# Scan of the RWKV mixer: level products of two heads in one whole-array matmul, and the 4x4 blocks' inverse as (1+A)(1+A^2)

## What was changed

The level-0 refinement from blocks of 2 to blocks of 4 is replaced: with A the part of the triangular matrix inside 4x4 blocks, its inverse is (1+A)(1+A^2), made of one squaring, two VectorE operations and two products. For levels 1 to 4 the products of a pair's two heads become one 128x128 by 64 matmul, whose weights are both heads' blocks with zeros elsewhere, made by VectorE with `pairmask`. ScalarE's `units` and VectorE's `first_level` are gone.

```diff
@@ -995,7 +995,7 @@
     q1, q2, k1, k2 = (qk[:, n] for n in range(4))
     with ExitStack() as mem:
         sb = lambda n, s=(P, G, NCC, CH), d=F32: mem.enter_context(nc.sbuf_tensor("sc_" + n, list(s), d))
-        AA, BD = sb("AA", (P, 2, G, 2, NCC, CH)), sb("BD", (P, 2, G, 2, NCC, CH))
+        AA, AB0, BD = sb("AA", (P, 2, G, NCC, CH)), sb("AB0", (P, G, NCC, 2, CH)), sb("BD", (P, 2, G, 2, NCC, CH))
...
         lmask = sb("lmask", (P, 1 + LEVELS, 2, G, CH), mybir.dt.uint8)
+        AB = [AB0, sb("AB1", (P, G, NCC, 2, CH))]
+        pairmask = sb("pairmask", (P, G, 2, CH))
+        XB, IB = sb("XB"), sb("IB")
+        fourmask = sb("fourmask", (P, 2, G, CH))
+        assert nc.sbuf_base <= K.base + HEADS_AT
...
@@ -1099,26 +1105,29 @@
                     pe.wait_ge(kT_set[g], 2 * (i + 1))
                     yield from products(g, i, k2, 3, bd_done[g])
 
+                def squared(g, i):
+
+                    pe.wait_ge(ib_set[g], i + 1)
+                    if i:
+                        pe.wait_ge(m_set[g], (LEVELS - 1) * i)
+                        pe.wait_ge(x_set[g], LEVELS * i)
+                    yield from heads(region(g, 0), m_done[g], (at(XB, g), at(AA[:, i % 2], g)))
+
+                def opened_fours(g, i):
+                    pe.wait_ge(square_set[g], i + 1)
+                    if i:
+                        pe.wait_ge(s_set[g], 2 * i - 1)
+                    beside(heads(region(g, 3), x_done[g], (at(M, g), at(IB, g)), o=1), heads(region(g, 1), x_done[g], (at(IB, g), at(M, g))))
+
                 def level(g, i, l):
-                    if l == 0:
-                        pe.wait_ge(ae_set[g], 2 * i + 1)
-                        pe.wait_ge(x0_set[g], i + 1)
-                        if i:
-                            pe.wait_ge(m_set[g], LEVELS * i)
-                            pe.wait_ge(x_set[g], LEVELS * i)
-                    else:
-                        pe.wait_ge(x_set[g], LEVELS * i + l)
-                    X = at(XX[:, i % 2, :, 0], g)
-                    if l == 0:
-                        yield from heads(region(g, 1), t_done[g], (X, unit), o=1)
-                    yield from heads(region(g, 0), m_done[g], (at(AA[:, i % 2, :, 1], g), X), o=1)
+                    pe.wait_ge(x_set[g], LEVELS * i + l)
+                    for c in range(NCC):
+                        last = nc.tensor.matmul(region(g, 0)[:, c, :], AB[i % 2][:, g, c].rearrange("p j k -> p (j k)"), XX[:, i % 2, g, 0, c, :],
+                                                start=True, stop=True)
+                    last.then_inc(m_done[g], 1)
 
                 def refine(g, i, l):
-                    pe.wait_ge(m_set[g], LEVELS * i + l + 1)
-                    if l == 0:
-                        pe.wait_ge(t_set[g], i + 1)
-                        if i:
-                            pe.wait_ge(s_set[g], 2 * i - 1)
+                    pe.wait_ge(m_set[g], (LEVELS - 1) * i + l)
                     XT = at(XX[:, i % 2, :, 1], g)
                     turned = heads(region(g, 3), x_done[g], (at(M, g), XT), k=1, o=1)
                     if l == LEVELS - 1:
@@ -1162,11 +1171,11 @@
                         beside(step(g, 0))
                 pe.wait_ge(state_ready, 1 + G)
                 for g in range(G):
-                    beside(level(g, 0, 0))
+                    beside(squared(g, 0))
                 for i in range(N):
                     ahead = i + 1 < N
                     for g in range(G):
-                        refine(g, i, 0)
+                        opened_fours(g, i)
                     for g in range(G):
                         if ahead:
                             beside(weigh_state(g, i), turned_keys(g, i + 1))
@@ -1175,28 +1184,22 @@
                     for l in range(1, LEVELS):
                         if ahead and l > 1:
                             beside(steps[l - 1](0, i + 1))
-                        beside(level(0, i, l))
+                        for g in range(G):
+                            level(g, i, l)
                         if ahead and l > 1:
-                            beside(level(1, i, l), steps[l - 1](1, i + 1))
-                        else:
-                            beside(level(1, i, l))
+                            beside(steps[l - 1](1, i + 1))
                         for g in range(G):
                             refine(g, i, l)
                     for g in range(G):
                         beside(solve(g, i))
                     for g in range(G):
                         if i + 1 < N:
-                            beside(finish(g, i), level(g, i + 1, 0))
+                            beside(finish(g, i), squared(g, i + 1))
                         else:
                             beside(finish(g, i))
 
             @block.scalar
             def _(act):
-                def units(g, i):
-                    if i >= 2:
-                        act.wait_ge(u_done[g], i - 1)
-                    nc.scalar.copy(XX[:, i % 2, g, 0], eye[:].unsqueeze(1).to_broadcast([P, NCC, CH])).then_inc(eye_set[g], 1)
-
                 def turned_keys(g, i):
                     act.wait_ge(kT_done[g], i + 1)
                     if i >= 2:
@@ -1205,24 +1208,13 @@
                         nc.scalar.activation(buf[:, i % 2, g], region(g, 6 + k), ACT.Copy, scale=scale).then_inc(kT_set[g], 1)
 
                 def opened(g, i, l):
-                    if l == 0:
-                        act.wait_ge(t_done[g], i + 1)
                     act.wait_ge(m_done[g], LEVELS * i + l + 1)
-                    if l:
-                        act.wait_ge(x_done[g], refined_by(i, l - 1))
-                    elif i:
-                        act.wait_ge(x_done[g], refined_by(i - 1, LEVELS - 1))
+                    act.wait_ge(x_done[g], refined_by(i, l - 1))
                     nc.scalar.copy(M[:, g], region(g, 0)).then_inc(m_set[g], 1)
-                    if l == 0:
-                        nc.scalar.copy(XX[:, i % 2, g, 1], region(g, 1)).then_inc(t_set[g], 1)
 
                 act.wait_ge(const_in, 16 * parts.LOADS)
                 for g in range(G):
-                    units(g, 0)
-                for g in range(G):
                     turned_keys(g, 0)
-                for g in range(G):
-                    opened(g, 0, 0)
                 for i in range(N):
                     for g in range(G):
                         act.wait_ge(w_done[g], i + 1)
@@ -1237,16 +1229,12 @@
                         for g in range(G):
                             if l == 1 and i + 1 < N:
                                 turned_keys(g, i + 1)
-                            elif l == 2 and i + 1 < N:
-                                units(g, i + 1)
                     for g in range(G):
                         act.wait_ge(u_done[g], i + 1)
                         if i:
                             act.wait_ge(s_done[g], i)
                         nc.scalar.copy(U[:, g], region(g, 6)).then_inc(u_set[g], 1)
                     for g in range(G):
-                        if i + 1 < N:
-                            opened(g, i + 1, 0)
                         act.wait_ge(s_done[g], i + 1)
                         nc.scalar.copy(q2[:, g, :, cols(g, i)], region(g, 5)).then_inc(y_set[g], 1)
 
@@ -1259,49 +1247,59 @@
                     dve.wait_ge(va_done[g], i + 1)
                     if i >= 2:
                         dve.wait_ge(s_done[g], i - 1)
-                        dve.wait_ge(x0_set[g], i - 1)
                     Vx.tensor_copy(V[i % 2][:, g], region(g, 5)).then_inc(va_set[g], 1)
-                    Vx.tensor_tensor(AA[:, i % 2, g, 0], region(g, 4), mask(0, g), ALU.mult).then_inc(va_set[g], 1)
+                    Vx.tensor_tensor(AA[:, i % 2, g], region(g, 4), fourmask[:, 0, g].unsqueeze(1).to_broadcast([P, NCC, CH]), ALU.mult).then_inc(va_set[g], 1)
 
                 def first_products(g, i):
                     dve.wait_ge(ae_done[g], i + 1)
-                    Vx.tensor_tensor(AA[:, i % 2, g, 1], region(g, 4), mask(1, g), ALU.mult).then_inc(ae_set[g], 1)
+                    Vx.tensor_tensor(AB[i % 2][:, g], region(g, 4).unsqueeze(2).to_broadcast([P, NCC, 2, CH]),
+                                     pairmask[:, g].unsqueeze(1).to_broadcast([P, NCC, 2, CH]), ALU.mult).then_inc(ae_set[g], 1)
+                    Vx.tensor_tensor(XB[:, g], region(g, 4), fourmask[:, 1, g].unsqueeze(1).to_broadcast([P, NCC, CH]), ALU.mult).then_inc(xb_set[g], 1)
                     Vx.tensor_tensor(ET[:, i % 2, g], region(g, 5), mask(4, g), ALU.mult).then_inc(ae_set[g], 1)
+                    dve.wait_ge(xb_set[g], i + 1)
+                    Vx.tensor_tensor(IB[:, g], XB[:, g], eye[:].unsqueeze(1).to_broadcast([P, NCC, CH]), ALU.add).then_inc(ib_set[g], 1)
 
                 def second_products(g, i):
                     dve.wait_ge(bd_done[g], i + 1)
                     Vx.tensor_tensor(BD[:, i % 2, g], ps[:, g, 3], smask[:, 2:4, g].unsqueeze(2).to_broadcast([P, 2, NCC, CH]),
```

(40 more changed lines are left out.)

## What the kernel has to compute

```python
def rwkv_scan(r, w, kh, ka, kt, v, s0, reverse):
    def step(s, inp):
        r_t, w_t, kh_t, ka_t, kt_t, v_t = inp
        s = (s * w_t[:, :, None, :]
             - jnp.einsum('bhvk,bhk->bhv', s, kh_t)[..., None] * ka_t[:, :, None, :]
             + v_t[..., None] * kt_t[:, :, None, :])
        return s, jnp.einsum('bhvk,bhk->bhv', s, r_t)
    ...
    y, s_fin = ...  # 8 heads of 64, forward and backward, 128 context and 512 latent tokens
```

## Baseline

| | |
|---|---|
| time, median of 3 runs (lowest, highest) | 4170.06 us (4169.2, 4170.9) |
| span of the profiled execution | 4167.8 us |
| TensorE busy, whole span | 3026.0 us (73%), 25020 instructions |
| VectorE, ScalarE busy, whole span | 2744.5 us (66%), 1600.3 us (38%) |
| stretch 400 to 630 us, in the scan: TensorE busy | 185.21 of 230.00 us |
| same stretch: VectorE, ScalarE busy | 106.30 us, 67.87 us |
| granted TensorE clock in that stretch | 1.00 |
| TensorE idle in 470 to 630 us before products of `heads`, releaser "issue" | 28.6 us in 32 gaps |

### Its profile

The page is one execution under the profiler, slowest core; times in us unless marked ns, Lnnn a source line. Parts: engine busy times, 40 slices in busy tenths (PEclk is TensorE's granted clock), DMA queues, the critical chain, the costliest instruction groups (busy, mean ns, idle before and its releaser), DMA issues.

```text
span 4167.8 us, 67998 instructions
## 1 busy us (share of the span) xinstructions
PE 3026.0 (73%) x25020; PEld 1449.8 (35%) x25020; DVE 2744.5 (66%) x6901; ACT 1600.3 (38%) x4955; POOL 1518.4 (36%) x1307
## 2 busy tenths in 40 slices
PE   8998878877875555689875868887675576665555
PEld 5645775433321111134421524442241241232111
DVE  2756446776666676667877566787656786756764
ACT  3534232433332332345533344553432463322332
POOL 0000000444344444434534444454444444434443
PEclk9999999999997877799977979998897897888787
DMA  4165004999999999999999999999999999999998
GB/s 171 41 248 227 7 4 159 416 419 420 419 410 420 414 416 420 410 418 414 411 397 390 419 420 419 415 420 413 398 419 421 420 419 417 414 419 419 411 421 334
DMA packets 228426, 1507.71 MB, mean 362 GB/s; under 512 B 31086, under 2 KB 32073, under 8 KB 57601
## 3 DMA queue, kind: packets, MB, share of 16 engines
q0 software_dynamic: 185216, 1343.99, 78.2%
q1 hardware_dynamic: 42440, 159.26, 9.8%
q10 hardware_dynamic: 442, 0.12, 0.0%
HBM read 1500.17 MB, written 3.10 MB: 361 GB/s over the span
## 4 chain that ended last, share of the span: by engine, by line
DMA 46%; PE 19%; DVE 8%; ACT 5%; issue 3%; POOL 3%; SPq 0%; POOLq 0%; PEldq 0%; ACTq 0%; DVEq 0%
DMA t_ring<-in_peer_uv,t_eidx 44%; PE t_ps L2463 9%; DVE t_ring L1791 5%; POOL t_ring L1653 3%; PE t_ps L2341 2%; PE t_ps L2360 2%; ACT t_dg L1982 1%; DMA t_wq<-in_cv_w_pw 1%; ACT t_wgt L1976 1%; PE t_ps L2389 1%; PE t_ps L2419 1%; ACT t_wgt L1971 1%; PE t_ps L2205 1%; PE t_ps L2464 1%; ACT L1971 0%
## 5 line engine op out<-in xcount | busy, mean ns | idle before, releaser
L1653 POOL DMA_INDIRECT t_ring<-in_peer_uv,t_eidx x1280 | 1505.7, 1176 | 2266.7 <-PE t_ps L2466 1751.9
L2463 PE MATMUL t_ps<-t_ring,t_dg 64*64 64x512 f32 x2560 | 1548.8, 736 | 1000.6 <-ACT t_dg L1982 968.0
L1791 DVE SCALAR_TENSOR_TENSOR t_ring<-t_ring,t_hring 128x1024 f32<-128x1024 f32 x1024 | 1255.7, 1226 | 769.4 <-DMA t_ring<-in_peer_uv,t_eidx 766.7
L2466 PE MATMUL t_ps<-t_ring,t_dg 64*64 64x512 f32 x2560 | 1565.5, 743 | 0.0
L2465 PE MATMUL t_ps<-t_ring,t_dg 64*64 64x512 f32 x2560 | 1565.3, 743 | 0.0
L2464 PE MATMUL t_ps<-t_ring,t_dg 64*64 64x512 f32 x2560 | 1565.1, 743 | 0.0
L2463 PEld LDWEIGHTS t_ps<-t_ring,t_dg 64*64 64x64 f32 x2560 | 342.6, 155 | 1988.7 <-issue 1960.5
L1971 ACT ACTIVATE t_wgt<-t_dots 128x2 f32<-128x2 f32 x640 | 130.2, 203 | 1917.3 <-DVE t_ring L1791 1916.4
L1982 ACT ACTIVATE t_dg<-t_eye,t_wgt 128x64 f32<-128x64 f32 x1280 | 376.6, 340 | 1.0 <-ACT t_wgt L1976 0.2
L2466 PEld LDWEIGHTS t_ps<-t_ring,t_dg 64*64 64x64 f32 x2560 | 343.8, 155 | 0.0
L2465 PEld LDWEIGHTS t_ps<-t_ring,t_dg 64*64 64x64 f32 x2560 | 343.6, 155 | 0.0
(11 more groups left out here) (382 smaller groups left out, 4471.1 us busy)
## 6 DMA issues: line engine op xcount, KB each, us to landing
ev_mod_place<-in_mod_w SPq DMA_DIRECT2D x40, 1024.0 KB, 9.4
t_wq<-in_peer_w_q SPq DMA_DIRECT2D x62, 512.0 KB, 8.0
t_ring<-in_peer_uv,t_eidx POOLq DMA_INDIRECT x1280, 13.9
t_wg<-in_cv_w_pw SPq DMA_DIRECT2D x32, 512.0 KB, 7.9
t_wq<-in_cv_w_pw SPq DMA_DIRECT2D x24, 512.0 KB, 8.1
fr_wring<-in_ab_w_in SPq DMA_DIRECT2D x21, 512.0 KB, 3.4
ev_mod_ring<-in_mod_w SPq DMA_DIRECT2D x8, 1024.0 KB, 18.2
t_wg<-in_peer_w_q SPq DMA_DIRECT2D x16, 512.0 KB, 8.0
```

What stands on the lines that cost most here:

```text
L1653: pool.indirect_dma_start(ring[:, place[n], :], None, table, bass.IndirectOffsetOnAxis(ap=eidx[:, s % 2, r:r + 1], axis=0)).then_inc(row_i ...
L1791: V.scalar_tensor_tensor(ring[:, place[n], 0:D], ring[:, place[n], 0:D], 1.0, h_of(j), ALU.mult, ALU.mult, accum_out=dots[:, j % 2, r:r + ...
L2463: nc.tensor.matmul(straight[low], diagonal[low], row[low, 0:512], **ends)
L2466: nc.tensor.matmul(crossed[low], diagonal[high], row[high, 512:D], **ends).then_inc(S["used"], 1)
```

## A guess before measuring

The prediction took TensorE, with its waits for instructions, to bound the ten scan chunks of 26.57 us. Its terms, 3.1 + 0.9 + 1.0 - 3.0, gave about +2 us a chunk, near +18 us: 4188 us, range 4152 to 4212.

## On the chip

Run time went up by 0.56%.

The changed kernel took 4196.12 us (median of 4 runs, 4191.38 to 4200.68) against 4170.48 us for the kernel before in the same comparison: a ratio of 1.0056, 95% interval 1.0043 to 1.0069. It is slower by about 26 us.

What follows compares the result with a forecast made beforehand.

Steps and rivals of the forecast that it cites:

- The whole-array term: TensorE's level products in the scan: 64 whole-array records a chunk at 85 ns, less 2.3 us already paid, +3.1 us.
- The gaps: TensorE's waits in the scan that no other engine ends, read as instruction waits, about 5 us a chunk; 3.0 us subtracted.
- The price of the new inverse: Per scan chunk: +0.9 us for TensorE's squaring in the finish's quarters, +1.0 us for VectorE's operations ahead of the masked copy.
- The other side: Instruction supply sets the pace throughout; a tenth fewer instructions shorten each scan chunk by 2.6 us, ending at 4144 us; faster 0.25.

## Review

### Why the prediction was right, and where its steps were not

**The direction was right.** The prediction was 4188 us, slower; the kernel took 4196.12 against 4170.48. The main cause is the whole-array level product. Put into the kernel before by itself it made 4197.17 us of 4170.09; with the change kept and only these products back in quarters, in the same order, the kernel took 4165.72 us. A level of both directions takes 1.93 us in 16 whole-array records, 121 ns each, against 1.08 us for its 32 quarter-array records with the change kept (0.94 at 29 ns, the pace of one pair of quarters). Half as many instructions therefore took nearly twice as long. Cutting the same matmul into two of 64 columns brought 30 ns a record and 4171.53 us (a single run, beside 4164.8 for the kernel before), so by this run it is the 128 columns that cost, not the 128 rows; matmuls of 64 rows by 128 columns were not tried. The Trainium skill, "TensorE: Matmul & The Clock Gate", section on LDWEIGHTS, states that a weight load costs by its columns and not by the contraction, columns / 1.2 ns, from which an estimate for 128 is 107 ns. The traces agree that rows cost nothing (a load of 128 rows by 64 columns took 137 ns on average, one of 64 by 64 took 135, one of 128 by 128 took 194), and 121 ns a record lies near the estimate.

**The whole-array term was mis-sized.** The prediction took 85 ns a record, the middle of 58 to 115, and so +3.1 us a chunk. The 121 ns measured lie above that range: 64 x 0.121 = 7.7 us less the 2.3 us that the prediction counted as paid before, +5.4 us. TensorE's busy time shows it. With only the levels changed it was busy 211.64 of 230 us where it was 185.21; times the chunk (30.27 and 27.79 us) that is 27.9 against 22.4 us, +5.5 us a chunk. With the whole change it is 214.61 of 230 us and 28.8 us a chunk, +6.4 us with the squaring's 0.9.

**That the number came so close is in part luck.** With 121 ns in place of 85 the prediction's own sum would be +4.3 us a chunk in place of +2.0, near +39 us in all by its own scale and beyond the +26 measured; its charge of 1.9 us a chunk for the new inverse erred the other way and covered for that, as the kernel with only the levels changed took 4197.17 us, no less than the change with its 4196.12. It also read the chunk, 26.57 us, from one of the short ones: eight chunks of the kernel before took 27.79 us on average.

**The gaps gave back a little more than forecast.** The prediction named 0.5 and 2 us a chunk and put 3.0 into its sum, an inconsistency of its own. TensorE's idle time went from 5.4 to 2.1 us a chunk, so 3.3 us. It is why 6.4 us more work lengthened the chunk by 3.1 only. The gaps shrink wherever TensorE is busy longer in a chunk: over the scan they were 45.5 us in the kernel before, 24.2 with only the inverse changed, 20.4 with only the levels changed, 9.2 with both. In the four kernels without whole-array matmuls in the scan (the one before, the one with only the inverse changed, the changed one with its levels in quarters or in column halves) TensorE executed 32.4 to 33.6 matmul records a microsecond from 400 to 630 us, whether it was busy for 185 or 210 of these 230 us; with whole-array matmuls it was 26.6 and 28.9. This fits a supply of instructions that runs at its own pace and catches up while the engine is slow, but no run changed that supply by itself. The Trainium skill, "Runtime: NRT & Kernel Launch", section "Instruction fetch mechanics", tells of instructions fetched in blocks of 16 KiB, mostly hidden. In the trace before, the instruction queue made 42 transfers with 0.69 MB from 470 to 630 us, which agrees with the size; whether the gaps are this fetch no run here shows.

**The price of the new inverse was wrong.** The prediction charged 0.9 us a chunk for the squaring in quarters that the finish needs and 1.0 us for VectorE's longer stretch. The squaring's time is in the trace: with the inverse alone TensorE was busy 23.3 us a chunk in place of 22.4. So are 6.6 us of waits for VectorE over the scan of the changed kernel. But with the inverse alone the kernel took 4162.18 us, 0.17% less than before (ratio 0.9974 to 0.9993), and with VectorE's operations moved out of the way the changed kernel took 4195.75, no less than with them in it. In the inverse-only kernel TensorE's idle time, its waits for VectorE included, fell from 5.4 to 3.5 us a chunk, which outweighs the 0.9 us of work.

**Not foreseen: the clock.** The prediction did not reckon with the clock. In the changed kernel's profile it fell to half in four places of the scan, and the chunks with a fall took 32.3 to 34.6 us against 28.9 to 31.0. The falls are not the main cause: with only the levels changed, seven chunks without one still took 30.1 us on average against 27.79. The parts measured alone add up to +27.1 - 7.9 = +19 us, and the change to +26. The falls may be in that difference. So may the gaps, which both parts shorten and which can be won only once: 1.9 us a chunk with the inverse alone, 3.0 with the levels alone, 3.3 with both. The runs do not separate the two, and the intervals alone leave room for several us.

**The other side did not happen.** Instruction supply as the pace of the whole scan would have given 4144 us. The gaps did shrink, but TensorE then had no more to win there: its own records had become the limit, with 214.61 of 230 us busy. Where the whole-array matmuls are left out this side is not refuted: the inverse alone takes away 32 of some 960 records a chunk, 3.3%, and its chunk is 3.7% shorter (26.75 against 27.79 us).

### What to carry to other kernels

Two 64x64 fp32 products on opposite quarters of the array already run side by side, so joining them into one 128x128 matmul padded with zeros saves instructions and loses time when the moving operand is only 64 columns wide: 2 records of 121 ns for the pair in place of 4 of 29 ns. Leave the two column halves to separate matmuls, which came every 30 ns even where each takes all rows (one run; it was no faster than the quarters). And a change of two parts is best timed part by part: here one gained about 8 us and the other cost 27.

### What was not expected of the hardware

Matmuls of 128 rows by 64 columns on the two column halves came every 30 ns, no slower than 64x64 quarters, though each sums over twice the rows. TensorE's clock fell to its lower level, 1.2 GHz, 1.5 to 2.2 us after the end of gaps of 1.32 to 1.88 us in the changed kernel. It did not need whole-array matmuls for that: with only the inverse changed, and every product of the scan in quarters, it fell to 0.50 at 448.8 us, 1.4 us after a gap of 1.86 us. Nor does the length of a gap decide it: the kernel before, with gaps up to 2.0 us, kept 1.00 in the stretch from 400 to 630 us. What does decide it is left open.
